# Paired weight chunks, earlier transposes, and a delta-rule product moved to GpSimd, in a kernel of two transformer blocks

### What is the reference?

```python
def first_block(x, ...):                       # DEPTH = 2
    for l in range(DEPTH):
        x = layer_norm(ALPHA * x + 0.5 * swiglu(x, wg[l,0], wu[l,0], wd[l,0]), ...)   # D_FF = 2816
        m = token_mix(x, w_in[l], w_out[l], ...)     # sparse attention, pooling, gated linear attention
        x = layer_norm(ALPHA * x + m, ...)
        x = layer_norm(ALPHA * x + 0.5 * swiglu(x, wg[l,1], wu[l,1], wd[l,1]), ...)

def second_block(x, ...):                      # DEPTH_2 = 4
    for i in range(DEPTH_2):
        h = rms_norm(x, norm_g[i, 0])
        m = (gdn_mixer, mlstm_mixer, diff_mixer)[i % 3](h, ...)
        x = x + rms_norm(m, norm_g[i, 1])
        h = rms_norm(x, norm_g[i, 2])
        x = x + rms_norm(square(relu(h @ w1[i])) @ w2[i], norm_g[i, 3])

def gated_delta_rule(q, k, v, g, beta):        # chunks of 64 tokens, 8 heads of 128
    gc = cumsum(g);  kb = kc * bc
    a_mat = strict(einsum(kb, kc) * decay)
    rhs = concat([vc * bc, kb * exp(gc)])      # keys times beta and decay
    sol = triangular_solve(I + a_mat, rhs)     # the inverse, in levels
    k_state = kc * exp(g_last - gc)            # keys times the state decay
    # then a scan over 4 chunks: new values, outputs, state
```

### What does the change do?

Seven edits. (1) `open_paired` replaces `open_stage` at the start of feed-forward (but the first), MLP, mix and diff: two chunks that lie in neighbouring slots are multiplied with one matmul of 512 moving columns, for k-steps 4 to 7 of tile 0 (all eight in later pairs) and for tile 1. A bank then holds a tile, and its halves the two chunks; ScalarE and VectorE read them by `pair_view`. `weights_used` rises by 2 at the end of the pair. Where one of the two pairs of slots wraps around and the other doesn't, the low parts are multiplied one chunk at a time. Diff pairs three pairs of its chunks. (2) Edges marked `late` run one or two more k-steps ahead of the transposes of tile 1. (3) At the edges into the mixers, the first half-tile (in diff both halves) is transposed inside the last rows of the MLP before, and its two copies move ahead in ScalarE's and VectorE's streams. (4) In the MLP the transposes of hidden parts 0 and 1 are spread over two places. (5) In the delta rule the gate rows are transposed inside the product of u=3, and head outputs are written and waited for by halves. (6) `keys_decayed` is made by GpSimd ahead of its two state-decay products, and no longer by VectorE. (7) In mix, two small steps change places. The core of the diff:

```diff
+                if soon is not None and ft == 0 and k == 2:
+                    soon()
...
+    def slots_swapped(n):
+        return turn_of[n] % SPLIT == SPLIT - 1, lo_at[n] == RAW - 1
+    def pair_half(n, a):
+        half = 1 - a if slots_swapped(n)[0] else a
+        return slice(half * CW, (half + 1) * CW)
+    def pair_view(n, a):
+        return ps[:, 0:2, pair_half(n, a)]
+    def of_both(parts, at, n_slots, k):
+        first, step = (0, n_slots - 1) if at == n_slots - 1 else (at, 1)
+        return parts[:, first:first + step + 1:step, k * CW:(k + 1) * CW]
+    def pair_steps(pe, n, t, steps):
+        swapped = slots_swapped(n)
+        both = ps[:, t, :].rearrange("p (a c) -> p a c", a=2)
+        for k in steps:
+            hi = of_both(w_hi, turn_of[n] % SPLIT, SPLIT, k)
+            x_hi, x_lo = (x_part[:, k, t * P:(t + 1) * P] for x_part in (aT_hi, aT_lo))
+            nc.tensor.matmul(both, x_hi, hi, start=k == 0, stop=False)
+            if swapped[0] == swapped[1]:
+                nc.tensor.matmul(both, x_hi, of_both(w_lo, lo_at[n], RAW, k), start=False, stop=False)
+            else:
+                for a in range(2):
+                    nc.tensor.matmul(ps[:, t, pair_half(n, a)], x_hi, by_cols(lo_slot(n + a))[:, k, :], start=False, stop=False)
+            last = nc.tensor.matmul(both, x_lo, hi, start=False, stop=k == KT - 1)
+        return last
...
+    def open_paired(pe, n, edge, first_tile=None):
+        xpass = edge["xpass"]
+        turned_set = lambda e: pe.wait_ge(aT_lo_set.sem, aT_lo_set.count(xpass, e))
+        first, second = range(0, 4), range(4, KT)
+        if not edge["early"]:
+            turn_tile(pe, edge, 0, edge.get("begun", 0))
+        turned_set(0)
+        pe.wait_ge(lo_ready, splits_made[n])
+        one_part(pe, n, 0, 0, first)
+        if edge["early"]:
+            turned_set(1)
+            one_part(pe, n, 0, 0, second)
+        pe.wait_ge(lo_ready, n + 2)
+        one_part(pe, n, 1, 0, first)
+        if edge["early"]:
+            turn_tile(pe, edge, 1)
+            one_part(pe, n, 1, 0, second)
+        else:
+            turned_set(1)
+            ahead = 7 if edge.get("late") else 6
+            pair_steps(pe, n, 0, range(4, ahead))
+            turn_tile(pe, edge, 1)
+            last = pair_steps(pe, n, 0, range(ahead, KT))
+            if first_tile is not None:
+                last.then_inc(first_tile, 1)
+        turned_set(2)
+        pair_steps(pe, n, 1, first)
+        turned_set(3)
+        pair_steps(pe, n, 1, second).then_inc(weights_used, 2)
...
+        ahead = 2 if edge.get("late") else 0
+        tokens_steps(pe, n + 1, 1, 0, range(4, 4 + ahead))
         turn_tile(pe, edge, 1)
-        tokens_part(pe, n + 1, 1, 0, 1)
+        tokens_steps(pe, n + 1, 1, 0, range(4 + ahead, KT))
...
+                    if b == 3 and mixer_next is not None and (q, r) in mixer_turns(mixer_next):
+                        turn_mixer(pe, mixer_next, mixer_turns(mixer_next).index((q, r)))
...
+        (open_paired if n0 else open_stage)(pe, n0, edge)
...
+        inside = {2: lambda: turn_hidden(pe, hid0, 0, 2), 3: lambda: pe.wait_ge(hid_lo, hid0 + 2)}
+        open_paired(pe, n0, edge)
...
+    def mixer_turns(q):
+        return ((1, 0), (2, 0)) if factor_behind(q) else ((2, 1),)
+    def turn_mixer(pe, q, half):
+        pe.wait_ge(pre_done.sem, pre_done.count(q // 2, 0))
+        turn_bank(pe, H, 0, half, not factor_behind(q))
...
-        by_act(0)
+        by_act(1)
...
+        split_high(act, n1 + 5)
         act.wait_ge(summed.sem, summed.count(l, 7))
         output_high(2, ps[:, 6, :])
-        split_high(act, n1 + 5)
...
+                turned_scalar(act, xpass, 0, inside)
         if into_mixer:
-            turned_scalar(act, xpass, 0)
+            turned_scalar(act, xpass, 0, [half for half in range(2) if half not in inside])
...
             token_factors(dve, a + 1)
+            for half in range(len(mixer_turns(a + 1))):
+                turned_vector(dve, xpass, 0, half)
         weighted_y(1, 1)
-        if following:
-            turned_vector(dve, xpass, 0, 0)
         added(1)
         if following:
...
+    DF_PAIRED = (0, 2, 8)
...
+            if u in DF_PAIRED:
+                pe.wait_ge(lo_ready, splits_made[n0 + u + 1])
+                pair_steps(pe, n0 + u, 0, range(KT)).then_inc(df_tile.sem, 1)
+            elif u - 1 in DF_PAIRED:
+                pair_steps(pe, n0 + u - 1, 1, range(KT)).then_inc(weights_used, 2)
+            else:
...
+        pool.wait_ge(gd_kc.sem, gd_kc.count(j, 3))
+        pool.wait_ge(gd_rkR.sem, gd_rkR.count(j, 0))
+        for t in range(TT):
+            nc.gpsimd.tensor_tensor(g_kbe[:, t, :, :], g_k[:, t, :, :], g_bre[:, t, :].unsqueeze(2).to_broadcast([P, HN, P]),
+                                    ALU.mult).then_inc(gd_kbe.sem, 1)
         for t in range(TT):
             pool.wait_ge(gd_kbe.sem, gd_kbe.count(j, t))
-            pool.wait_ge(gd_rkR.sem, gd_rkR.count(j, 0))
             nc.gpsimd.tensor_tensor(g_k[:, t, :, :], g_k[:, t, :, :], g_rkes[:, t, :].unsqueeze(2).to_broadcast([P, HN, P]),
...
+        def gate_rows():
+            done(gd_ga, 0)
+            gates_turned(pe, g_ab, 3, SEQ).then_inc(gd_cwT.sem, 1)
...
+                features_product(pe, n0 + u, bank, between=lambda: middle(u), soon=gate_rows if u == 3 else None)
...
-            pe.wait_ge(out_set, group_count(i, t))
             for half in range(2):
+                pe.wait_ge(out_set, outputs_set(i, t, half))
                 turn_bank(pe, M, t, half)
...
-        def keys_decayed(t):
-            if t == 0:
-                done(gd_kc, 3)
-                ch.wait()
-            nc.vector.tensor_tensor(g_kbe[:, t, :, :], g_k[:, t, :, :], each(g_bre[:, t, :]), ALU.mult).then_inc(gd_kbe.sem, 1)
...
-            nc.vector.tensor_tensor(M4[:, t, :, :], g_prod[t], each(head_rs(i, t)), ALU.mult).then_inc(out_set, 1)
+            for hh in range(2):
+                hs = heads_of(hh)
+                nc.vector.tensor_tensor(M4[:, t, hs, :], g_prod[t][:, hs, :], each(head_rs(i, t))[:, hs, :], ALU.mult).then_inc(out_set, 1)
...
-            if u == 9:
-                keys_decayed(0)
             if 9 <= u <= 13:
                 right_set(u - 8)
-            if u == 9:
-                keys_decayed(1)
...
+        return dict(xpass=xpass, src=x, scaled=False, early=False, begun=1 if q % 3 == 1 else 2, late=True,
...
+        return dict(xpass=xpass, src=H, scaled=not factor_behind(q), early=False, begun=len(mixer_turns(q)) if q else 0,
+                    late=q and not factor_behind(q), fill={} if q else {(0, None): 3, (1, None): 8}, ready=lambda pe, t: pe.wait_ge(pre_done.sem, pre_done.count(q // 2, t)))
...
```

More of the change, by code:

```diff
@@ new lines, in one_part @@
+    def one_part(pe, n, a, t, steps):
+        hi, lo = by_cols(hi_slot(n + a)), by_cols(lo_slot(n + a))
+        s = slice(t * P, (t + 1) * P)
+        for k in steps:
+            product(pe, ps[:, t, pair_half(n, a)], aT_hi[:, k, s], aT_lo[:, k, s], hi[:, k, :], lo[:, k, :],
+                    a == 0 and k == 0, a == 1 and k == KT - 1)
+    def open_paired(pe, n, edge, first_tile=None):
[27 more added lines that the diff above has]
+        pair_steps(pe, n, 1, second).then_inc(weights_used, 2)
@@ L818, in mlp_tensor @@
             else:
[L819 to L820 removed]
+                wide_product(pe, n0 + u, 4 + 2 * (s % 2), between=inside.get(s))
+        hidden_last_rows(pe, MLP_ORDER, n0, hid0, 3 * DEPTH + 2 * i + 1, mixer_next=2 * i + 2 if i + 1 < DEPTH_2 else None)
     def mlp_scalar(act, i):
@@ L898, in turn_bank, with turned_scalar @@
         last.then_inc(turned.sem, 1)
-    def turned_scalar(act, xpass, t):
-        for half in range(2):
+    def turned_scalar(act, xpass, t, halves=(0, 1)):
+        for half in halves:
             act.wait_ge(turned.sem, turned.count(xpass, 2 * t + half))
@@ L1774, in addnorm_scalar @@
         early = a % 6 == 0
+        inside = range(len(mixer_turns(a + 1))) if into_mixer else ()
         for b in range(4):
@@ L1920, in two_block_model, with outputs_set @@
     head_ss, head_rs = (lambda i, g, c=c: small[:, c + 16 // GROUPS[i] * g:c + 16 // GROUPS[i] * (g + 1)] for c in (240, 256))
+    def outputs_set(i, g, half=1):
+        per = [2 if k % 3 == 0 else 1 for k in range(DEPTH_2)]
+        return sum(n * k for n, k in zip(GROUPS[:i], per)) + (g * per[i] + half + 1 if per[i] == 2 else g + 1)
     def output_group(i, g):
@@ L2418, in diff_scalar, with tile_projected @@
         n0 = start["in", i]
+        def tile_projected(u, t):
+            if t:
+                act.wait_ge(weights_used, n0 + u + 2)
+            else:
+                act.wait_ge(df_tile.sem, df_tile.count(0, DF_PAIRED.index(u)))
+            act.wait_ge(pre_rs.sem, pre_rs.count(i, t))
+            kind, j = DF_ORDER[u]
+            dst = v8[:, t, CW * j:CW * (j + 2)].rearrange("p (a c) -> p a c", a=2) if kind == "v" else qk_tok[:, j % 2, t, :, :]
```

(14 more changed lines are left out.)

98 lines of the change are left out of this document (47 added, 51 removed).

### Where does the old version spend its time?

The page is one execution under the profiler, slowest core; times in us unless marked ns, Lnnn a source line. Parts: engine busy times, 40 slices in busy tenths (PEclk is TensorE's granted clock), DMA queues, the critical chain, the costliest instruction groups (busy, mean ns, idle before and its releaser), DMA issues. The chain is left out here.

```text
span 2358.6 us, 39266 instructions
## 1 busy us (share of the span) xinstructions
PE 2325.4 (99%) x16820; PEld 2062.5 (87%) x16820; DVE 1567.7 (66%) x2133; ACT 1157.1 (49%) x1573; POOL 159.1 (7%) x177
## 2 busy tenths in 40 slices
PE   9999999999999999999999999999999999999998
PEld 8889888888889888899888899888898888998887
DVE  5566775666576865768666657766677656867665
ACT  5444744435435644466554445534465334665432
POOL 0100000020000100002210000100001001012000
PEclk9999999999999999999999999999999999999999
DMA  7766355666655466453265644556445565433662
GB/s 247 244 214 137 108 186 189 214 187 214 209 148 150 127 210 208 145 168 109 73 214 189 205 154 143 181 194 213 154 142 177 187 206 156 139 110 108 205 210 94
DMA packets 320829, 405.14 MB, mean 172 GB/s; under 512 B 48720, under 2 KB 281264, under 8 KB 320656
## 3 DMA queue, kind: packets, MB, share of 16 engines
q1 hardware_dynamic: 314992, 383.50, 51.6%
q0 software_dynamic: 5664, 19.13, 2.6%
HBM read 401.55 MB, written 1.05 MB: 171 GB/s over the span
## 5 line engine op out<-in xcount | busy, mean ns | idle before, releaser
L468 DVE TENSOR_TENSOR w_lo<-raw,w_hi 128x2048 fp32r<-128x2048 f32 (+1 forms) x355 | 796.4, 2267 | 60.5 <-ACT w_hi L461 59.6
L461 ACT CAST w_hi<-raw 128x2048 fp32r<-128x2048 f32 (+1 forms) x355 | 672.1, 1894 | 303.4 <-PE ps L484 227.6
L512 PE MATMUL ps<-aT,w_hi 128*128 128x512 f32 x2048 | 511.3, 392 | 0.0
L512 PEld LDWEIGHTS ps<-aT,w_hi 128*128 128x128 f32 x2048 | 373.3, 188 | 70.2
L482 PE MATMUL ps<-w_hi,h_hi 128*128 128x512 f32 x864 | 339.2, 393 | 0.7 <-DVE h_lo L1970 0.6
L483 PE MATMUL ps<-w_lo,h_hi 128*128 128x512 f32 x864 | 337.4, 391 | 0.0
L484 PE MATMUL ps<-w_hi,h_lo 128*128 128x512 f32 x864 | 336.3, 389 | 0.0
L482 PE MATMUL ps<-w_hi,aT 128*128 128x256 f32 (+2 forms) x992 | 300.6, 303 | 6.8 <-DVE aT L910 4.6
L514 PEld LDWEIGHTS ps<-aT,w_lo 128*128 128x128 f32 x2048 | 279.4, 190 | 20.0
L484 PE MATMUL ps<-w_hi,aT 128*128 128x256 f32 (+2 forms) x992 | 294.0, 296 | 0.0
L483 PE MATMUL ps<-w_lo,aT 128*128 128x256 f32 (+2 forms) x992 | 294.0, 296 | 0.0
(11 more groups left out here) (397 smaller groups left out, 2687.0 us busy)
## 6 DMA issues: line engine op xcount, KB each, us to landing
raw<-in_mlp_w SPq DMA_DIRECT2D x124, 1024.0 KB, 5.3
raw<-in_ffn_wg SPq DMA_DIRECT2D x43, 1024.0 KB, 5.3
raw<-in_ffn_wu SPq DMA_DIRECT2D x43, 1024.0 KB, 5.3
raw<-in_ffn_wd SPq DMA_DIRECT2D x40, 1024.0 KB, 4.9
raw<-in_gdn_w_in SPq DMA_DIRECT2D x32, 1024.0 KB, 5.9
raw<-in_mlstm_w_in SPq DMA_DIRECT2D x12, 1024.0 KB, 5.4
raw<-in_diff_w_in SPq DMA_DIRECT2D x12, 1024.0 KB, 5.2
raw<-in_w_in SPq DMA_DIRECT2D x8, 1024.0 KB, 5.2
```

What stands on the lines that cost most here:

```text
L461: nc.scalar.copy(used_part(hi_slot(n), n), used_part(raw_slot(n), n)).then_inc(hi_ready, 1)
L468: nc.vector.tensor_tensor(used_part(lo_slot(n), n), used_part(raw_slot(n), n), used_part(hi_slot(n), n).bitcast(F32), ALU.subtract).then_i ...
L512: nc.tensor.matmul(ps[:, bank + ft, :], hi[:, k, c], aT[:, k, :], start=k == 0, stop=False)
```

### How fast was the old version?

| | us |
|---|---|
| median of 3 runs | 2362.7 (2360.6 to 2364.1) |
| the profiled execution | 2360.35 |
| its span, first to last instruction | 2358.6 |
| TensorE busy | 2325.4 |
| VectorE, ScalarE, GpSimd busy | 1567.7, 1157.1, 159.1 |

### Did it help?

The edit hardly moved the run time (+0.43%).

The changed kernel takes 2371.8 us (median of 6 runs, 2370.3 to 2373.2) against 2361.9 before (6 runs beside them): a ratio of 1.0043, interval 1.0033 to 1.0053. The forecast was 2369. The profiled execution took 2373.16 us with a span of 2371.4. It is the slowest of its six runs, while the profiled execution of before (2360.35) lies just under the fastest of its six (2360.6); so between the two traces lie 12.8 us, between the medians 9.9.

What follows compares the result with a forecast made beforehand. TensorE, busy 2325.4 of 2358.6 us, was taken as the bound. Gains of 8.7 against losses of 14.9 (13.3 + 1.6) gave net +6.2: a profiled 2366.6 and a median of 2369 us, range 2355 to 2376.

Steps and rivals of the forecast that it cites:

- What bounds the kernel, and the place: TensorE bounds; in each delta rule's middle VectorE's chain to the first inverse level is within 0.2 us of delaying it.
- The collision: Before the inverse, four GpSimd products each cost VectorE 1.7 us, 6.8 a stage; 13.3 us lost over both delta rules.
- R1: Rival: GpSimd gives way to VectorE, so no collision where it hurts in the delta rules; 2354.0 us, chance 0.20.
- R2: Rival: two of the four GpSimd products slip in before the inverse level; 2360.7 us, no measurable change, chance 0.12.
- The clock: After each delta-rule stall TensorE may run at half pace: bounds 0 to 2.7 us, 0.8 taken each, 1.6 in all.
- R3: Rival: TensorE's clock falls in both delta-rule stalls and the full 2.7 us is paid; 2373 us, chance 0.10.
- The other edits: All but the keys' move: gains of 4.9, 1.0, 1.8, 0.6 and 0.5 us, less 0.7 in mix.
- Pairing: 512-column matmuls at stage openings: 96 k-steps gain 0.039 us each and 48 gain 0.026, 4.9 us in all.
- Norm edges and mix: Later turns of tile 1 gain 0.2 us at five norm edges, 1.0 us; mix's changed order loses 0.7 us.
- Mixer edges: Earlier half-tile transposes gain 0.4 us before diff and 0.7 each before mlstm and the second delta rule, 1.8 us.
- The second by the two products before the hidden layer is needed: At paired openings, the later start of silu or relu was to be hidden by two products.
- the first is hidden by the loads' lead: At paired openings, the first chunk's slot comes free some 2.9 us later; loads running ahead were to hide this.

Runs made afterwards that it cites:

- the keys alone: The kernel before with one edit: the keys' products moved to GpSimd ahead of its other two; 2373.3 us (4 runs), 1.0050 of before.
- the keys back: The changed kernel with the keys' products (`keys_decayed`) made by VectorE at u=9 again, all else kept; 2363.0 us (10 runs), ratio 1.0004.
- the longer filler: The changed kernel; TensorE multiplies the identity 56 times ahead of its wait for the first inverse level, in both delta rules; 2381.9 us (4 runs), 1.0081.
- the filler of 64: Kernel with the keys' products on VectorE again, plus 32 8-column multiplications (64 matmuls in the trace) ahead of the second delta rule; 2372.3 us (4 runs), 1.0045.

### Why the prediction held, and where it was off

*What bounds the kernel, and the place.* Right. The chain at 1067 to 1079 had 0.2 us to spare, and the delay came through to TensorE.

*The collision.* Right in mechanism, place and size: 6.8 us forecast, 6.79 in VectorE's rows; TensorE's wait 6.6 forecast, 6.67; R1 and R2 are out. Who is served next, which "SBUF — State Buffer" of the Trainium skill left open, came out as read from the small operation of the earlier trace rows: at each boundary.

*The clock.* The bounds held, the value taken was wrong: 0.8 us a stage, measured 2.2 and 2.4, near the upper end of 2.7. R3 was right in its mechanism, and with it the rule of the Trainium skill, "TensorE: Matmul & The Clock Gate"; I had put 0.10 on it. The reason to doubt it, that the trace had no idle stretch to show it, was no reason for a value near the lower end. The 5.4 us that the upper bound rests on reach from TensorE's first matmul (1.05) to the rise of the granted clock (6.57), not "to its first product", which starts at 8.29.

*What the stall covers.* I let 0.6 us come back (the wait for L3209). 4.4 did: once TensorE is late it no longer meets its waits for ScalarE and VectorE, and the waits for its own instruction loads shrink as well. The edit's whole price was 11.3 us by the run with the keys alone, not 13.3 + 1.6 - 0.6 = 14.3.

*The other edits.* Forecast -8.1, measured +1.0 (2363.0 against 2362.0). This is the large error, 9 us, and it was hidden by the total. Its parts by the stage table and the rows:
- Pairing: sized 4.9 (its own terms add up to 5.0). Block 1 gives two thirds to four fifths of the pitch's arithmetic.
- Norm edges and mix: block 1's stages won 2.5 to 2.6 us in all, forecast 2.3 (2.0 of pairs, 1.0 of edges, 0.7 lost in mix). Right in sum.
- Mixer edges: mlstm won 0.45 and diff, pairs included, 2.05, when the 0.9 moved into the MLP is taken off; forecast 0.7 and 2.1. Near for diff. For mlstm the prediction had read a row wrongly: the two waits of 0.44 and 0.42 us for the scaled tile (L1743) both stand at the edge into the first delta rule (1004.9 and 1014.2), which the edit leaves as it was, and the changed kernel still has them. Before mlstm and the second delta rule only the 0.51 of the earlier trace rows could go, and it went in both.
- "The second by the two products before the hidden layer is needed", and "the first is hidden by the loads' lead": the failed step. A queue's waits of 1448.9 us say that loads are ahead on average; at a stage's opening they are not. The pair's two loads are issued together and the first lands 9.4 us after its issue instead of 4.7, and the cast that waits for it holds the copies behind it. With the keys back it costs waits of 0.66 to 0.84 us in three MLPs, 2.3 us, and undoing it shortened them by 3.1; in the changed kernel the waits are 1.9 us.
- Head outputs in halves: forecast 0.5 in all; the waits fell by 1.0, the stage didn't show it apart. Gate rows: the two waits of 0.45 us became one of 0.11 at each next step; 0.7 won, forecast 0.6.
- With the keys back there is a gap of 3.4 us, a wait for an instruction load, with a slow stretch of 1.2 behind it, and a slow stretch of 1.6 us without a stall. Nothing in the prediction spoke of either. Together they are 6 us, as large as its whole net. The changed kernel has the second kind too, at 2015 (1.6 us). That the removed matmuls brought the gap about is likely from the counts, and not shown; why the clock falls without a stall stays open.

The two prices don't add up to the 9.9 us measured (11.3 + 1.0 = 12.3), since in the changed kernel the gap of 3.4 us behind the stall is gone too: on top of the other edits the keys cost 8.8. So the time (2369 forecast, 2371.8 measured) was met in part by luck: a loss taken 3 to 5 us too large stood against gains taken 9 us too large.

### What carries over to other kernels?

Before work moves to an idle engine, ask when it can start there, not only how long it takes: an engine with nothing to do starts at the earliest moment, and here that was the one moment at which VectorE had no slack. A wait that holds it back for 10 us made the same edit cost nothing (2362.8 us against 2363.0). Price a stall at its length plus the slow stretch behind it, less the waits that it swallows. And where a difference of a few us appears in a stage that was not edited, look at the "issue" waits and at the granted clock there before explaining it by the edit.

### What did the runs show that I had not expected?

- GpSimd's 128x1024 product and VectorE's operations with two SBUF inputs alternate strictly when both are queued, 1.70 us added for each product, four of four times, in both stages.
- Half pace comes without a stall as well. With the keys back, the first delta rule has a granted clock of 0.81 from 1034 to 1040, in a stretch of small matmuls that TensorE runs without a gap; it costs 1.6 us. The same 32 matmuls (L2697 in the kernel before) take 5.20 us from their first start to the next product in four of the 28 passages in the fourteen traces, and 3.57 in the others. The four are the keys back in the first delta rule, the changed kernel in the second, and the longer filler in both. Stretches of matmuls with 8 columns stand just ahead each time, as in the filler of 64, in which the clock fell too; but the same stretches stand in the other 24 passages, where it didn't. The window with the keys back:

```profile
1034.00:1040.00 6.00, 6.00 (x44) 6.00 (x43) 5.76 (x15) 3.63 (x5) 0.00 (x0) 0.81 0.20 67
```

- The 960 matmuls of 64x64 in a delta rule took 16.0 to 20.0 us from start to start, waits for instructions and others included, in fourteen traces with the same code for the inverse.
- A matmul of plain fp32 with 8 columns is no cheaper than one with 128: 0.112 us from start to start in the filler at full clock (1981.2 to 1986.0), 0.214 at half, against 0.113 for 128 columns at full clock.
